# A two-layer hybrid decoder on eight cores: the first feed-forward moved three chunks ahead of the second, the second one's first weight conversions spread over two jobs, and the loads of job 0 in another order

## The chip, the cores and the metric

The program runs on all eight cores of one Trainium2 chip. Each core gets one sequence of the batch and computes it alone; nothing is exchanged. The metric is the device time of the slowest core in microseconds. Before the change three timed runs took 5249.94, 5449.08 and 5606.04 us (median 5449.08 us).

## What is computed

The reference runs two layers over x of 4096 rows by 1024 columns per core. One layer is

```
x += 0.5 * post1(SwiGLU_1(pre1(x)))                      # FFN1: 1024 -> 2 x 2816 -> 1024
x +=       post2(W_out . concat[gn(A), gn(B), gn(C)])     # mixer on pre2(x), one projection W_in feeds A, B, C
x += 0.5 * post3(SwiGLU_2(pre3(x)))                      # FFN2, weights of its own
```

pre, post and gn are RMS norms with gains. A is a gated linear recurrence behind a convolution of 4 taps, B is attention over a window of 128 keys with 8 query heads and 2 key heads, C is a gated convolution of 31 taps with a layer norm. A, B and C need state of the rows before; the feed-forwards need none. All weights arrive in f32 in HBM.

## The kernel before, in words

**Chunks, lanes, jobs, units.** The rows are cut into 8 chunks of 512 (TCH), and with two layers there are NP = 16 chunks p: 0 to 7 are layer 0 and 8 to 15 layer 1, which reads what layer 0 wrote to HBM (xs). A lane (p, 1) is FFN1 of a chunk, (p, 2) its FFN2. A lane has NU = 34 units: 22 of gate and up (16 matmuls of 128x512 each, lines L484 and L496) and 12 of down (L514, L527, L539; 176 matmuls in all), so 528 matmuls. LANES is the order of the lanes and JOBS the same with lanes 0 and 1 run as one job, unit by unit in turn. Before, the order is (0,1)+(1,1) as job 0, then (2,1), (0,2), (1,2), (3,1), (2,2), (4,1), (3,2) and so on to (15,1), (14,2), (15,2): job 30 is the last. UN gives the number n of each unit.

**The mixer.** The mixer of chunk k is cut into slots 0 to 62 (TensorE, ScalarE, VectorE, GpSimd and SyncE each have a part in a slot). MU(k, s) says behind which unit slot s stands. Mixers 0, 1 and 15 are put into 27 to 30 units, one job; mixers 2 to 14 have one slot per unit and run over two jobs: (k-1, 2), from unit 5 on, and the lane behind it. (k, 2) starts after that. Mixer k needs (k, 1) finished.

**Order.** Every engine walks the same list of units n with a program of its own, in order, and they meet in semaphores. At one n ScalarE does: squares of down outputs, conversions (CAST_AT), its mixer part, squares of rows for the next norm, the tanh of the gate, the softmax part. SyncE issues every DMA of the kernel: at one n the loads of weight slabs (FWL_AT, which wait until TensorE has read the slab that held the place), its mixer part, the transposes of normed rows (turn_rows), stores and loads of x, stores of converted slabs, loads of f32 pieces (stage). A wait of SyncE holds everything behind it.

**Weights.** A slab is 128 x 2048 bf16 (512 KB): 22 for gate/up and 12 for down in each FFN of each layer. Its f32 form is two pieces of 512 KB. cast(i) on ScalarE (L774 with a gain, L758 for down weights, L762 for W_out) turns the two pieces into a bf16 slab, which is then written to scratch HBM (store_slab) and later read back into the ring FW of NRING = 6 places. Kinds of conversion: "in" goes straight into the ring for a unit that is about to use it, "mx" into the mixer's ring MW, "bg" into one of two spare tiles ST[2], ST[3], from which it is stored. Before: job 0 makes its 34 slabs "in"; job 1 makes 12 "bg" (4 of W_out, 8 of FFN2's gate/up); job 2, which is (0, 2), makes the other 26 of FFN2 "in", while it runs; layer 1's 79 follow, one per 5 units, from UN[4,0]+3 on (the job of lane number 4).

**Rows.** Each norm of a row tile of 128 rows is four steps: ScalarE squares (L802), GpSimd takes the root (L1227, L1231), VectorE scales into XB (L993, two buffers), SyncE transposes by DMA into XNT[p % 3] (L1457). The tile for (p, 1) is X[p % 3], loaded a job before; X[p % 3] is free then, because chunk p-3 was finished two jobs before.

Of the kernel before, what the change touches and what calls it, by code (L numbers as in the profile page):

```python
# [19 lines left out]
NT = 4  # L20
# [45 lines left out]
UNITS = []  # L66
for _fs in JOBS:
    for _i in range(NU):
        UNITS += [(f, _i) for f in _fs]
# [113 lines left out]
for r in range(NU):  # L183
    u = slab_end(r - NRING) + 1 if r >= NRING else (0, 0, 1, 2, 3, 4)[r]
# [3 lines left out]
N_EARLY = 8  # L188
_b = 0
for key in [(nm, 0, 0) for nm in MKEYS[7:]] + [("gu2", 0, s) for s in range(N_EARLY)]:  # L190
    _cv.append((UN[2, 0] + 3 + (5 * _b) // 2, 2, key, "bg", _b))
    _b += 1
for r in range(2 * NU + N_EARLY, 3 * NU):
    _cv.append((slab_end(r - NRING) + 1, 0, slab_key(r), "in", r))
_u = UN[4, 0] + 3
# [10 lines left out]
STORE_AT = table()  # L206
STAGE_AT = table()

PIECES = []
HELD = []  # L210
_held = {}
for i, (u, key, kind, dst) in enumerate(CV):
    CAST_AT[u].append(i)
    if kind == "bg":
        PIECES.append((0, 1))
        STAGE_AT[u - (2 if u < UN[3, 0] else 4)].append(i)
        STORE_AT[u + 1].append(i)
    else:
        PIECES.append(((0, 1), (2, 3), (4, 5))[i % 3] if u < 48 else ((0, 1), (2, 3))[i % 2])
        STORE_AT[u].append(i)  # L220
    HELD.append(_held.get(PIECES[i]))
    _held[PIECES[i]] = i

NEXT_OF = {}
for i, (u, key, kind, dst) in enumerate(CV):
    if kind != "bg":
        if HELD[i] is None:
            STAGE_AT[0].append(i)
        elif CV[HELD[i]][2] == "bg" or CV[i - 1][2] == "bg":
            STAGE_AT[u - 3].append(i)  # L230
        else:
            NEXT_OF.setdefault(HELD[i], []).append(i)
# [40 lines left out]
def build():  # L273
# [9 lines left out]
    with ExitStack() as es:  # L283
# [91 lines left out]
        def cv_dest(i):  # L375
# [5 lines left out]
            return ST[2 + dst % 2][:].bitcast(BF16)  # L381
# [339 lines left out]
        def scalar_program(act):  # L721
# [21 lines left out]
            def cast(i):  # L743
# [5 lines left out]
                if kind == "bg" and i > 1 and CV[i - 2][2] == "bg":  # L749
                    wait_stored(act, i - 2)  # L750
# [42 lines left out]
            def row_square(p, stage, t):  # L793
                i = PN[p, stage, t]
                if stage == 1:
# [757 lines left out]
```

## Time and profile before

| | |
|---|---|
| timed runs | 5249.94, 5449.08, 5606.04 us |
| the profiled execution | 4839.16 us, span of its slowest core 4837.6 us (cores 4814.3 to 4837.6) |
| mean granted TensorE clock of that core | 0.981 |
| TensorE busy | 4556.3 us, 94% of the span |
| VectorE busy | 2970.1 us, 61% |
| ScalarE busy | 2046.9 us, 42% |
| DMA | 988.95 MB, mean 204 GB/s |

The table is of one execution, of the slowest core. Busy time of TensorE counts matmuls whose ends are modelled, so it can hide waits shorter than a matmul; the time from one job's first weight load of L484 to the next job's is the better measure, and the stretches below are cut there.

### The profile page before, as it was taken

What the parts mean: (1) busy time and instruction counts of PE and PEld (TensorE: products, weight loads), DVE (VectorE), ACT (ScalarE), POOL (GpSimd) and SP (SyncE); (2) the same over time, 40 slices, a digit from 0 to 9 for tenths busy, and PEclk for the clock granted to TensorE, in tenths of its full rate; (3) what the DMA queues carried; (4) which work ended last, traced back from release to release, by engine and by line L of the source; (5) the groups of instructions that cost most, each with busy time, mean ns of one, the idle gap of its engine ahead of it and who ended that gap; (6) DMA issues with size and microseconds to landing.
All of it is one profiled execution on the core that took longest, in us unless ns stands there. A gap on an engine that the chain in (4) does not pass through costs nothing.

```text
span 4837.6 us, 75448 instructions; the slowest of 8 cores (4814.3 to 4837.6 us)
## 1 busy us (share of the span) xinstructions
PE 4556.3 (94%) x22023; PEld 2088.6 (43%) x22468; DVE 2970.1 (61%) x4967; ACT 2046.9 (42%) x4305; POOL 499.9 (10%) x989
## 2 busy tenths in 40 slices
PE   4997869999999999999999999999999999999989
PEld 2443323444444444444444444444444444444434
DVE  2347555756667475674756667475766747576663
ACT  4655564544444454554433333333333333333431
POOL 0010101110011110011010011101001110100110
PEclk9999989999999999999999999999999999999999
DMA  8876767887878889897865566555555655555534
GB/s 241 285 236 206 212 214 226 258 234 229 256 227 253 234 228 255 243 272 227 249 195 171 170 180 191 167 179 168 167 178 172 194 170 174 165 166 166 163 92 165
DMA packets 594590, 988.95 MB, mean 204 GB/s; under 512 B 268200, under 2 KB 376976, under 8 KB 594192
## 3 DMA queue, kind: packets, MB, share of 16 engines
q1 hardware_dynamic: 594192, 984.10, 68.5%
q8 instruction: 193, 3.16, 0.3%
q14 instruction: 205, 1.68, 0.1%
HBM read 810.94 MB, written 114.29 MB: 191 GB/s over the span
## 4 chain that ended last, share of the span: by engine, by line
PE 72%; DVE 8%; issue 7%; DMA 5%; ACT 5%; SPq 2%; POOL 1%; DVEq 0%; ACTq 0%; POOLq 0%
PE ps L484 21%; PE ps L496 19%; PE ps L527 8%; PE ps L554 7%; PE ps L701 4%; PE ps L539 4%; PE ps L514 3%; DMA xnt<-xb 2%; DVE mf L1006 2%; DMA st<-ffn_w_down 2%; DMA st<-ffn_w_gu 1%; DVE x L984 1%; PE ps L651 1%; DVE t L961 1%; ACT fw L774 1%
## 5 line engine op out<-in xcount | busy, mean ns | idle before, releaser
L484 PE MATMUL ps<-xnt,fw 128*128 128x512 bf16 x5499 | 1352.5, 386 | 147.7 <-DVE t L961 90.7
L496 PE MATMUL ps<-xnt,fw 128*128 128x512 bf16 x5500 | 1331.2, 382 | 7.3 <-issue 0.2
L961 DVE SCALAR_TENSOR_TENSOR t<-t,ps 128x512 f32<-128x512 f32 x704 | 481.9, 685 | 720.2 <-ACT t L734 719.5
L484 PEld LDWEIGHTS ps<-xnt,fw 128*128 128x128 bf16 x5632 | 543.9, 99 | 806.3 <-issue 206.0
L734 ACT ACTIVATE t<-ps 128x512 f32<-128x512 f32 x704 | 417.0, 595 | 1058.3 <-PE ps L484 1025.7
L496 PEld LDWEIGHTS ps<-xnt,fw 128*128 128x128 bf16 x5632 | 556.1, 99 | 681.9 <-issue 30.8
L527 PE MATMUL ps<-fw,ht 128*128 128x512 bf16 x2912 | 654.8, 381 | 6.9 <-DVE t L961 3.0
L1006 DVE SCALAR_TENSOR_TENSOR mf<-cin,par,mf 128x512 f32<-128x512 bf16 x960 | 661.0, 743 | 0.0
L967 DVE TENSOR_TENSOR ht<-t,ps 128x512 bf16<-128x512 f32 x682 | 468.9, 687 | 167.4 <-PE ps L496 131.9
L527 PEld LDWEIGHTS ps<-fw,ht 128*128 128x128 bf16 x2976 | 291.2, 98 | 364.6 <-issue 27.0
L1227 POOL TENSOR_SCALAR sm<-sm 128x1 f32<-128x1 f32 x256 | 73.9, 289 | 3153.5 <-ACT xnt L802 1815.1
L554 PE MATMUL ps<-xnt,mw 128*128 128x512 bf16 x1630 | 378.4, 380 | 4.9 <-DMA xnt<-xb 3.1
L539 PE MATMUL ps<-fw,ht 128*128 128x512 bf16 x1457 | 332.3, 379 | 1.6
L975 DVE TENSOR_TENSOR t<-ps,gf 128x512 f32<-128x512 f32 x252 | 164.7, 684 | 232.8 <-ACT jk L790 232.4
L1231 POOL TENSOR_TENSOR sm<-sm,nh 128x1 f32<-128x1 f32 x448 | 295.3, 659 | 67.9 <-POOL sm L1229 1.3
L802 ACT ACTIVATE xnt<-x 128x1024 bf16<-128x1024 f32 x192 | 201.4, 1050 | 186.3 <-DVE x L1156 164.2
L790 ACT ACTIVATE jk<-ps 128x512 bf16<-128x512 f32 x256 | 150.8, 591 | 277.1 <-PE ps L539 276.1
L554 PEld LDWEIGHTS ps<-xnt,mw 128*128 128x128 bf16 x1664 | 163.0, 98 | 200.6 <-issue 6.5
L993 DVE TENSOR_SCALAR xb<-x,sm 128x1024 bf16<-128x1024 f32 x192 | 142.1, 748 | 175.0 <-POOL sm L1231 91.3
L514 PE MATMUL ps<-fw,ht 128*128 128x512 bf16 x977 | 222.4, 381 | 15.6 <-DVE t L975 14.9
L1148 DVE TENSOR_TENSOR mf<-ps,gmx 128x512 f32<-128x512 f32 x128 | 85.6, 687 | 241.1 <-ACT mf L918 241.1
L539 PEld LDWEIGHTS ps<-fw,ht 128*128 128x128 bf16 x1488 | 145.6, 98 | 180.6 <-issue 9.1
(160 smaller groups left out, 3791.4 us busy)
## 6 DMA issues: line engine op xcount, KB each, us to landing
fw<-scr_gu SPq DMA_DIRECT2D x646, 512.0 KB, 5.5
fw<-scr_dn SPq DMA_DIRECT2D x290, 512.0 KB, 4.4
st<-ffn_w_gu SPq DMA_DIRECT2D x160, 512.0 KB, 7.9
st<-ffn_w_down SPq DMA_DIRECT2D x76, 512.0 KB, 7.6
scr_gu<-st SPq DMA_DIRECT2D x52, 512.0 KB, 6.1
mw<-scr_w SPq DMA_DIRECT2D x48, 512.0 KB, 3.7
scr_gu<-fw SPq DMA_DIRECT2D x36, 512.0 KB, 5.9
x<-x SPq DMA_DIRECT2D x32, 512.0 KB, 10.7
```

The lines of the kernel that those rows point to most:

```text
L484: ins = pe.matmul(bank(bg), w[:, kc * 256 + (j % 2) * 128:kc * 256 + (j % 2) * 128 + 128], xnt[:, kc, :], start=kc == 0, stop=kc == 7)
L496: ins = pe.matmul(bank(bg + 1), w[:, kc * 256 + (j % 2) * 128:kc * 256 + (j % 2) * 128 + 128], xnt[:, kc, :], start=kc == 0, stop=kc == 7)
L514: ins = pe.matmul(bank(fbank(f) + t), ht(f)[:, 4 * qq + jl, t * 128:(t + 1) * 128], w[:, jl * 512:(jl + 1) * 512], start=qq == 0 and jl == ...
L527: ins = pe.matmul(bank(fbank(f) + t), ht(f)[:, 4 * q + jl, t * 128:(t + 1) * 128], w[:, jl * 512:(jl + 1) * 512], start=q == 0 and jl == 0 ...
L539: ins = pe.matmul(bank(fbank(f) + t), ht(f)[:, j, t * 128:(t + 1) * 128], w[:, (j % 4) * 512:(j % 4 + 1) * 512], start=False, stop=j == 21)
L554: ins = pe.matmul(bank(b), w[:, kc * 256 + c * 128:kc * 256 + c * 128 + 128], xnt[:, kc, :], start=kc == 0, stop=kc == 7)
L734: return act.activation(out, in_, func, **kw)
L802: act.activation(junk, xrow(p, t).rearrange("p (a b) -> p a b", a=8), AF.Square, scale=1.0 / 32.0, accum_out=sm(i % 8)).then_inc(s.psq, 1)
L961: dve.scalar_tensor_tensor(tt, tt, 1.0, bank(fbank(f) + 2 * (j % 2)), ALU.add, ALU.mult).then_inc(s.q, 1)
L967: dve.tensor_tensor(ht(f)[:, j, :], tanh_tile(f, j)[:], bank(fbank(f) + 2 * (j % 2) + 1), ALU.mult).then_inc(s.h, 1)
L1006: dve.scalar_tensor_tensor(YC[:, cc, :], CIN[:, cc, i:i + TCH], par(l, "ccw", cc * 31 + i), YC[:, cc, :], ALU.mult, ALU.add).then_inc(s.ta ...
L1231: return pool.tensor_tensor(out, tmp, NH[:], ALU.pow)
```

## The change

LANES now puts (k+3, 1) behind (k, 2): (0,1)+(1,1), (2,1), (0,2), (3,1), (1,2), (4,1), ... (12,2), (15,1), (13,2), (14,2), (15,2). The three tiles X[p % 3] and XNT[p % 3] are then still in use by chunk p-3 when the first norm of chunk p is made: its rows are read through the one tile ST[3] (load_xt), 128 at a time, and x itself is loaded later, in units 3 to 9 of (p, 1). Mixers 1 to 11 and 15 have one slot per unit over two jobs, mixers 12, 13 and 14 get 44 to 45 units each, mixer 0 keeps its 29. In job 0 lane 0 runs two units ahead of lane 1. All of FFN2's conversions are "bg": 26 in job 1 (one per 1.25 units) and 12 in job 2 (one per 1.5 units). They have one spare tile, ST[2], where there were two. Pieces are staged one by one, as each is free. In job 0 the first weight pieces and the first transposes are issued before chunk 1 of x, and the small parameters at n = 8 (were n = 2), their preparation at n = 20 (was n = 4).

```
-LANES = [(0, 1), (1, 1), (2, 1), (0, 2), (1, 2)]
-for _k in range(2, 15):
-    LANES += [(_k + 1, 1), (_k, 2)]
-LANES.append((15, 2))
+LANES = [(0, 1), (1, 1), (2, 1)]
+for _k in range(NP):
+    LANES.append((_k, 2))
+    if _k + 3 < NP:
+        LANES.append((_k + 3, 1))
...
+UNITS = [(0, 0), (0, 1)]
+for _i in range(NU):
+    UNITS += [(1, _i)] + ([(0, _i + 2)] if _i + 2 < NU else [])
...
+MBASE = {0: (UN[2, 0] + 3, 29)}
+for _k in range(1, 12):
+    MBASE[_k] = (UN[LANE[_k - 1, 2], 0] + 5, LAST_SLOT)
+for _k in range(12, 15):
+    MBASE[_k] = (MBASE[11][0] + 64 + 45 * (_k - 12), 44)
+MBASE[15] = (UN[LANE[13, 2], 0] + 5, LAST_SLOT)
...
-            _pn.append((UN[JOBS[m][-1], 22 + 2 * _t if m else 26 + _t], 0, _t, (_p, 1, _t)))
+            _pn.append((UN[1, 28 + _t] if _p == 2 else UN[LANE[_p - 3, 2], 22 + 3 * _t], 0, _t, (_p, 1, _t)))
...
-    _cv.append((UN[2, 0] + 3 + (5 * _b) // 2, 2, key, "bg", _b))
...
-for r in range(2 * NU + N_EARLY, 3 * NU):
-    _cv.append((slab_end(r - NRING) + 1, 0, slab_key(r), "in", r))
+for b, key in enumerate([(nm, 0, 0) for nm in MKEYS[7:]] + [("gu2", 0, s) for s in range(22)]):
+    _cv.append((UN[2, 0] + 1 + (5 * b) // 4, 2, key, "bg", 0))
+for b in range(12):
+    _cv.append((UN[3, 0] + 1 + (3 * b) // 2, 2, ("dn2", 0, b), "bg", 0))
...
-            return ST[2 + dst % 2][:].bitcast(BF16)
+            return ST[2][:].bitcast(BF16)
...
-                if kind == "bg" and i > 1 and CV[i - 2][2] == "bg":
-                    wait_stored(act, i - 2)
+                if kind == "bg":
+                    if CV[i - 1][2] == "bg":
+                        wait_stored(act, i - 1)
+                    else:
+                        act.wait_ge(s.cast, 2 * i)
...
-                if stage == 1:
+                if stage == 1 and p >= 3:
+                    act.wait_ge(s.xt, 16 * (4 * (p - 3) + t + 1))
+                    act.wait_ge(s.u_mm, GU[LANE[p - 3, 2], NJ - 1] + 1)
...
+            def load_xt(p, t):
...
+                if p > 3 or t > 0:
+                    sp.wait_ge(s.pxb, PN[(p, 1, t - 1) if t else (p - 1, 1, 3)] + 1)
...
+                sp.dma_start(ST[3][:], src[r0:r0 + 128, :]).then_inc(s.xt, 16)
...
+                    u = UN[LANE[p - 3, 2], 18] if t == 0 else UN[LANE[p - 3, 2], 20 + 3 * t]
+                    xt_at.setdefault(u, []).append((p, t))
...
+                for e, (p, st, t) in enumerate(PXB_AT[n]):
                     turn_rows(p, st, t)
+                    if n == 0 and e == 3:
+                        for tt in range(NT):
+                            load_x(1, tt)
+                        for i, h in NEXT_OF[None][4:]:
+                            stage(i, h)
+                for p, t in xt_at.get(n, ()):
+                    load_xt(p, t)
...
-                if n == 2:
+                if n == 8:
                     late_params()
```

## Rows read from the trace of the kernel before

**Rows 1.** The page, part 1: busy us (share of the span) x instructions.

```profile
PE 4556.3 (94%) x22023; PEld 2088.6 (43%) x22468; DVE 2970.1 (61%) x4967; ACT 2046.9 (42%) x4305; POOL 499.9 (10%) x989
```

**Rows 2.** Busy time by stretch: length, busy (instructions) per engine, PEclk, DMA share, GB/s.

```profile
39.50:301.80 262.30, 233.82 (x1035) 104.36 (x1057) 79.48 (x137) 152.22 (x329) 9.66 (x19) 0.95 0.86 264
301.80:525.40 223.60, 178.78 (x862) 80.51 (x877) 150.78 (x257) 120.18 (x257) 28.46 (x62) 0.93 0.67 205
525.40:775.90 250.50, 191.12 (x860) 84.04 (x877) 142.50 (x244) 146.30 (x301) 20.16 (x42) 0.87 0.69 211
...
2520.00:2803.90 283.90, 280.26 (x1378) 129.46 (x1405) 186.34 (x317) 100.19 (x209) 31.22 (x62) 1.00 0.59 175
...
3655.40:3800.20 144.80, 143.11 (x669) 65.74 (x682) 100.03 (x146) 54.24 (x92) 17.23 (x29) 1.00 0.55 164
...
4508.10:4713.10 205.00, 177.68 (x861) 80.72 (x877) 144.49 (x248) 83.20 (x169) 22.56 (x47) 0.93 0.40 119
```

**Rows 3.** Waits of TensorE in 0:302: who waited for whom, us, times, longest.

```profile
PE ps L484 <- DMA xnt<-xb: 25.3, 2, 22.6
PE ps L484 <- DVE t L961: 19.6, 1, 19.6
```

**Rows 4.** The same view, 302:776.

```profile
PE ps L484 <- DVE t L961: 35.6, 12, 7.5
```

**Rows 5.** Timeline, 0:100: start, us, engine line op tiles, [idle before <-releaser].

```profile
17.23 1.40 DVE L993 TENSOR_SCALAR xb<-x,sm 128x1024 bf16<-128x1024 f32 x2
...
20.25 25.74 SPq L1457 DMA_TRANSPOSE xnt<-xb  x8
30.09 1.06 ACT L802 ACTIVATE xnt<-x 128x1024 bf16<-128x1024 f32 x1 [4.58 <-DMA x<-x]
...
39.55 3.57 PE L484 MATMUL ps<-xnt,fw 128*128 128x512 bf16 x8 [22.62 <-DMA xnt<-xb]
...
48.11 3.33 PE L484 MATMUL ps<-xnt,fw 128*128 128x512 bf16 x8 [2.65 <-DMA xnt<-xb]
...
59.91 3.65 SPq L1322 DMA_DIRECT2D par<-attn_sinks  x2
...
75.35 0.43 SPq L1334 DMA_DIRECT2D gmx<-mix_post_g  x1
...
93.44 3.57 PE L484 MATMUL ps<-xnt,fw 128*128 128x512 bf16 x8 [19.56 <-DVE t L961]
```

**Rows 6.** The DMA view, 302:525: totals, then issues, KB each, median us to landing.

```profile
DMA packets 33628, 45.60 MB, mean 204 GB/s; under 512 B 16128, under 2 KB 24320, under 8 KB 33611
...
scr_gu<-st SPq DMA_DIRECT2D x8, 512.0 KB, 5.6
```

**Rows 7.** Groups by line, ScalarE, 302:525 and then 525:776.

```profile
L774 ACT ACTIVATE st<-st,par 128x256 bf16<-128x256 f32 x64 | 26.4, 502 | 1.5 <-DMA st<-ffn_w_gu 1.4
...
L758 ACT ACTIVATE fw<-st 128x1024 bf16<-128x1024 f32 (+1 forms) x24 | 23.3, 989 | 22.1 <-DMA st<-ffn_w_down 19.3 <-PE ps L527 2.7
```

**Rows 8.** Timeline at the end of lane (10, 2), per engine.

```profile
3471.48 1.89 PE L484 MATMUL ps<-xnt,fw 128*128 128x512 bf16 x8
...
3474.93 5.34 PE L527 MATMUL ps<-fw,ht 128*128 128x512 bf16 x23
...
3477.54 1.04 ACT L802 ACTIVATE xnt<-x 128x1024 bf16<-128x1024 f32 x1
...
3479.91 0.75 DVE L993 TENSOR_SCALAR xb<-x,sm 128x1024 bf16<-128x1024 f32 x1 [0.91 <-POOL sm L1231]
...
3516.61 1.67 PE L484 MATMUL ps<-xnt,fw 128*128 128x512 bf16 x7
```

**Rows 9.** The DMA view, 1200:2380.

```profile
fw<-scr_dn SPq DMA_DIRECT2D x80, 512.0 KB, 5.3
...
x<-x SPq DMA_DIRECT2D x12, 512.0 KB, 11.5
```

**Rows 10.** The DMA view, 2380:4838.

```profile
x<-xs SPq DMA_DIRECT2D x28, 512.0 KB, 5.8
...
xnt<-xb SPq DMA_TRANSPOSE x96, 3.3
```

More of the change, by code:

```diff
@@ L64 @@
 NU = 34
[L66 to L69, printed above, removed]
+UNITS = [(0, 0), (0, 1)]
+for _i in range(NU):
+    UNITS += [(1, _i)] + ([(0, _i + 2)] if _i + 2 < NU else [])
+for _fs in JOBS[1:]:
+    UNITS += [(_fs[0], _i) for _i in range(NU)]
 UN = {fi: n for n, fi in enumerate(UNITS)}
@@ L205 @@
 CAST_AT = table()
-STORE_AT = table()
-STAGE_AT = table()
+for i, c in enumerate(CV):
+    CAST_AT[c[0]].append(i)
 PIECES = []
-HELD = []
+HELD = {}
+NEXT_OF = {}
 _held = {}
+_n = 0
 for i, (u, key, kind, dst) in enumerate(CV):
-    CAST_AT[u].append(i)
     if kind == "bg":
-        PIECES.append((0, 1))
-        STAGE_AT[u - (2 if u < UN[3, 0] else 4)].append(i)
-        STORE_AT[u + 1].append(i)
-    else:
[L219 to L232, printed above, removed]
+        ring = (0, 1, 3) if u < UN[3, 14] else (0, 1)
+        PIECES.append((ring[_n % len(ring)], ring[(_n + 1) % len(ring)]))
+        _n += 2
+    else:
+        PIECES.append(((0, 1), (2, 3), (4, 5))[i % 3] if u < 50 else ((0, 1), (2, 3))[i % 2])
+    for h, sl in enumerate(PIECES[i]):
+        HELD[i, h] = _held.get(sl)
+        NEXT_OF.setdefault(HELD[i, h], []).append((i, h))
+        _held[sl] = (i, h)
+LAST3 = _held[3]
 def stage_slots(i):
@@ L356, in xrow, with nrow @@
             return v if hh is None else v[:, hh * 512:(hh + 1) * 512]
+        def nrow(p, stage, t):
+            return ST[3][:] if stage == 1 and p >= 3 else xrow(p, t)
         def par(l, name, i=0, n=1):
@@ L1460, in sync_program @@
             for p in range(2, NP):
-                u = 30 if p == 2 else UN[LANE[1, 2], 6] if p == 3 else UN[LANE[p - 1, 1], 6]
+                u = 30 if p == 2 else UN[LANE[p, 1], 3]
                 for t in range(NT):
                     x_at.setdefault(u + 2 * t, []).append((p, t))
+            xt_at = {}
+            for p in range(3, NP):
+                for t in range(NT):
+                    u = UN[LANE[p - 3, 2], 18] if t == 0 else UN[LANE[p - 3, 2], 20 + 3 * t]
+                    xt_at.setdefault(u, []).append((p, t))
             gf_at = {UN[JOBS[m][0], 2]: m for m in range(1, len(JOBS))}
@@ L1469, in sync_program @@
             params()
-            for i in STAGE_AT[0][:2]:
-                stage(i)
-            for t in range(NT):
-                load_x(1, t)
-            for i in STAGE_AT[0][2:]:
-                stage(i)
+            for i, h in NEXT_OF[None][:4]:
+                stage(i, h)
             for n in range(NN):
@@ L1499, in sync_program @@
                     vec(GF, "ffn1_post_g" if LANES[f][1] == 1 else "ffn2_post_g", LANES[f][0] // 8, s.gf)
[L1500 removed]
+                for i in CAST_AT[n]:
+                    for h in range(2):
+                        for nx in NEXT_OF.get((i, h), ()):
+                            stage(*nx)
                     store_slab(i)
[L1502 to L1507 removed]
+                if n == 8:
                     late_params()
```

124 lines of the change are left out of this document (54 added, 70 removed).

## The prediction

> **What bounds it now.** I read the busy shares first. TensorE is busy 94% of the span [rows 1], so it is the bound, and only time in which it waits can be won. A warm matmul takes 0.2156 us: 16 of them stand between 3471.48 and 3474.93 [rows 8]. A lane of 528 is then 113.8 us. A pair of jobs with one mixer, undisturbed, takes 283.9 us [rows 2]; without its two lanes (227.7) the mixer costs 56.2 us. With these two prices the stretches show where time is lost [rows 2]: job 0 takes 262.3 for 227.7 (34.6 lost, and 39.5 before it starts), job 1 223.6 for 170.0 (53.6), job 2 250.5 for 170.0 (80.5), job 29 with mixer 15 squeezed into it 205.0 for 170.0 (35.0). The view of waits splits job 0's loss: 19.6 us once before L484 and 25.3 for transposed rows, 22.6 of them the start [rows 3]. In jobs 1 and 2 L484 waits 35.6 us for VectorE [rows 4], which waits for tanh on ScalarE behind conversions, and the granted clock is 0.93 and 0.87 [rows 2]. Undisturbed pairs show 1.00. That is what the change can reach.
>
> **The start.** The timeline [rows 5] shows VectorE scaling the first rows at 17.23, but their transposes issued at 20.25 only, behind chunk 1 of x and its pieces, and SyncE is at these eight until 46; the first FFN matmul is at 39.55, the second unit at 48.11. After the change the transposes go out as rows are scaled, about 18; two rounds through XB's two buffers (scale 0.7, issue 1.2, landing 3.3 [rows 10]) give a start near 27. Units 0 and 1 both need chunk 0 alone. But chunk 1 is asked for only then, about 24. It was squared from 30.09 on [rows 5]; now about 36, and with four squares of 1.04 and two rounds of transposes unit 2 starts near 47, where unit 1 stood at 48.1. That is one unit (3.45) and 1 us: 4.5. Then the stall that ends at 93.44: SyncE issues small parameters from 59.91 to 75.35, 15.4 us in which no piece of weight goes out, and ScalarE's preparation waits for them. At n = 8 the same 15.4 us have cover: slabs up to the eleventh are staged, and the next is needed at unit 19, 11 units or 38 us later. So the 19.6 us go. Together 24; I take **-20**, as job 0 already moves 264 GB/s at a DMA share of 0.86 [rows 2]. Ends: 0 (the transfers bind) and -32 (the start gives its 12.5 us in full).
>
> **Job 1.** It gets 26 conversions where it had 12. A conversion is eight L774, 26.4/8 = 3.3 us [rows 7]; and with one spare tile the next may not write before the store of the last has landed. The store is issued behind two pieces on SyncE (about 0.9 for the three), and lands after 5.6 us [rows 6]. Cycle: 3.3 + 0.9 + 5.6 = 9.8 us. 25 cycles are 245 us; a first unit (6.6) and the 1.75 behind the last conversion (11.5) make 263. ScalarE is in order, so tanh and the mixer stand behind that wait, and TensorE behind them: it is no longer hidden. In four units of mixer 0 SyncE waits for attention rows that ScalarE makes only after its conversion, with the store behind: 4 us each by the look of the softmax chain, an estimate, 16 in all. I take 279, **+56**. Ends: store landing in 3 us, the size of the transposes' 3.3 [rows 10], gives 7.2 a cycle, 214, which hides beside the mixer (0); landing in 8.7 gives 12.9, 357 with the 16, +133. Bytes: 45.6 MB before [rows 6], 14 more conversions at 1.5 MB make 66.6 MB; over 279 us 239 GB/s, below job 0's 264, so transfers do not bind before the store's latency does.
> The Trainium skill (Trainium Kernel Development and Optimization, Best Practices) tells to double-buffer so that DMA overlaps compute; one spare tile for two is the opposite, and job 1 is where the trace will tell. The skill's DMA: Bandwidth & Descriptors (Anatomy of one DMA) fits a transfer, on the GpSimd path, as 2.0 us plus bytes over 436e3: 3.2 us for 512 KB. By that estimate the cycle is 7.4 us and job 1 costs nothing more; the trace's 5.6 speaks against it.
>
> **Job 2 and the jobs behind it.** Before: job 2, 250.5; 13 pairs from 775.9 to 4508.1; job 29, 205.0; the last job. After: one pair (jobs 2 and 3 with mixer 1), ten pairs, four jobs with mixers 12 to 14, one pair (mixer 15), the last job. The ten pairs and the last job are the same work as before and cancel; ten pairs end at 3655.4. Left before: 250.5 + 852.7 + 205.0 = 1308.2. After: the first pair 283.9, plus 18 because 12 conversions (two L758 of 0.99, so 2.0 + 0.9 + 5.6 = 8.5 us each, 102 us) fill its first 18 units, which take about 5 us each undisturbed: 302. Four jobs and three mixers are 4 x 113.8 + 3 x 56.2 = 623.8; at 44 units for 60 slots the squeeze costs something: at 27 units it cost 35.0 for one mixer [rows 2], at 60 nothing, 44 is in the half of the way and waits grow at the end, so 4 each, 636 (ends 624 and 660). The last pair 283.9. Sum 1222, which is **-86**.
>
> **The rows of chunk p through one tile.** 13 chunks (3 to 15), always just before (p, 1). The square of tile 0 needs (p-3, 2)'s last gate matmul; in the trace the lane's down part starts at 3474.93, the square of the next norm at 3477.54 (behind a mixer part), scaling ends at 3480.7, and the next lane starts at 3516.6 [rows 8]. From square to scaled is 3.1 us. With one tile each of three more rows waits for the scale before it, is loaded (L), squared, rooted and scaled: L + 3.3. The last transpose lands at 3480.7 + 3(L + 3.3) + 3.4 = 3494.0 + 3L. TensorE waits if L is over 7.5. In layer 1 L is 5.8 [rows 10]: hidden. In layer 0 while conversions run it is 11.5 at the old place [rows 9], which would cost 12 us; but the new loads stand beside down slabs, which land in 5.3 [rows 9], so I take 9 for chunks 3 to 7, 4.5 us each, **+22** (ends 0 and 60). Transposes can't start before the end of the gate part, so there is no gain here. The second load of x waits for chunk p-3's store, nine units before anyone needs x: nothing. The extra 26 MB are under 3% of all: nothing. If that cover fails, SyncE's slab loads behind the wait are next.
>
> **Sum.** -20 + 56 - 86 + 22 = -28 us on 4839.16 us (span 4837.6, 1.6 around it): 4811, or 0.6% less. The three timed runs stand 8 to 16% above the profiled execution, which its trace can't explain, so I carry the share: 5449 x 0.994 = 5417.
>
> **Rivals.**
> - **The stores do not hold ScalarE.** They land in 3 to 4 us, or tanh has enough lead; job 1 stays at 224, and the row chain is hidden. For it: TensorE idles 20% of job 1 before [rows 2], so there is room. Against: 5.6 measured with less traffic [rows 6]. -20 - 86 = -106, and up to -140 if job 1 loses some of its 53.6: 4715, -2.5%, 5311 on the runs' scale. Faster. Chance 0.27. (The 3.2 us worked out from the Trainium skill's DMA page, DMA: Bandwidth & Descriptors, would mean this case.)
> - **The single row tile becomes the bound** at every (p, 1). For it: x lands in 11.5 us [rows 9]; five engines' queues are in the chain. Against: 5.8 in layer 1. It decides from L over 7.5, by 3 us per us of L; at L = 11.5 in all 13 places it is 156 instead of 22, and with that the sum is +106: 4945, +2.2%, 5569. Slower. Chance 0.11.
> - **Job 1 at the upper end** (landing 8.7): +133 for +56, sum +49, 4888, within 2%. Chance 0.12.
> - **The change does not reach its place:** what is lost in jobs 1 and 2 is the low clock after short waits, not the conversions, so the same loss comes back in other units. Of the 80.5 of job 2 half stays: sum +12, within 2%. Chance 0.1.
> - My forecast: 0.4.
>
> **Numbers.** 2% of 4839 is 97 us, about what a measurement of this kernel can tell from no change. Faster by more: the first rival, 0.27 (a fifth of it falls within 2%, some of the forecast's lower end replaces it). Slower by more: 0.12. Within: 0.61. The range: on the profiled execution 4715 to 4905, which is 5311 to 5524 on the runs' scale. The runs before scatter by -199 and +157 around their median; of a median of three I allow half: 5225 to 5590.
>
> **What would show it.** The first FFN matmul near 27 and no wait over 5 us before L484 until 100: the start. In job 1, ScalarE idle before L774 and L762 with the landing of scr_gu from st as releaser, about 5 us times 25: the stores; its length 279. Job 2 near 157 and no clock below 0.95 in it. Before the first L484 of (p, 1) a wait for transposed rows of 3 to 6 us for chunks 3 to 7 and none later. Jobs 24 to 27 in 636 us together. The prediction is wrong if job 1 is below 235 or above 320, if (p, 1) waits over 8 us in layer 1, or if the mixers at 44 units lose as much each as mixer 15 did.

## The result, and the profile after

The change made the kernel slower: 1.026 times the time before, with a 95% interval of 1.021 to 1.031. The median of six runs is 5305.95 us, against 5209.37 us for the kernel before in the same sessions. The forecast was 5417 us and 0.6% less, so the time lies in the range (5225 to 5590), but the sign is wrong. That it lies in the range is luck: on the scale of the profiled execution the range was 4715 to 4905, and the fastest of the six executions of the changed kernel took 4953.95 us, where the kernel before has 4840.08 (1.024 times). The runs scatter because the cores of one die often ran at a lower granted clock than the others; the ratio leaves those runs out, and the stretches below are read on cores that were not disturbed in them.

The profiled execution of the changed kernel took 5044.48 us. Spans and granted clocks of its cores, from the view of the cores:

```profile
core 0: 5043.0 us, clock 0.951
...
core 4: 4916.7 us, clock 0.977
...
die 0 (median of its cores): 4987.3 us, clock 0.955
die 1 (median of its cores): 4926.5 us, clock 0.976
```

I read core 4, as in [rows 2]. It takes 4916.7 us against the 4837.6 before: 79.1 more. Before the change it was the slowest of its die, so I set the medians of cores 4 to 7 beside it in the table: 4926.5 us for 4827.7, 98.9 more. Its stretches, cut where jobs end (start:end, length, busy time and instructions of PE, PEld, DVE, ACT and POOL, the granted clock, the DMA share, GB/s):

```profile
28.90:287.20 258.30, 236.41 (x1056) 104.82 (x1057) 80.79 (x138) 155.64 (x336) 15.29 (x31) 0.95 0.92 281
287.20:613.60 326.40, 200.74 (x878) 86.07 (x877) 147.57 (x251) 162.32 (x365) 22.77 (x50) 0.82 0.68 210
613.60:789.60 176.00, 153.44 (x682) 67.32 (x683) 101.35 (x147) 73.44 (x117) 17.35 (x32) 0.94 0.78 250
789.60:930.20 140.60, 138.21 (x724) 63.72 (x723) 86.28 (x166) 66.34 (x171) 14.56 (x32) 1.00 0.83 246
930.20:3797.90 2867.70, 2821.30 (x14039) 1295.88 (x14040) 1853.25 (x3087) 1192.86 (x2510) 288.49 (x610) 1.00 0.73 219
3797.90:4509.10 711.20, 635.06 (x3159) 288.29 (x3158) 469.25 (x796) 263.93 (x545) 74.77 (x151) 0.97 0.50 155
4509.10:4793.70 284.60, 283.09 (x1403) 130.04 (x1404) 183.26 (x306) 95.42 (x199) 25.02 (x53) 0.99 0.52 159
4793.70:4916.70 123.00, 114.34 (x530) 51.67 (x528) 46.71 (x70) 20.61 (x41) 6.96 (x12) 0.98 0.51 163
```

In order these are job 0, job 1, job 2, job 3, the ten pairs of jobs 4 to 23, the four jobs 24 to 27 with mixers 12 to 14, the last pair, and the last job. Against the prediction's own terms:

| part | measured on core 4 | medians of cores 4 to 7 | predicted |
|---|---|---|---|
| start and job 0 | ends at 287.2 for 301.8: -14.6 | -11.4 | -20 |
| job 1 | 326.4 for 223.6: +102.8 | +101.0 | +56 (279) |
| jobs 2, 3, 24 to 29, for 1308.2 | 316.6 + 711.2 + 284.6 = 1312.4: +4.2 | +7.3 | -86 (302 + 636 + 283.9) |
| ten pairs, with the row chain | 2867.7 for 2879.5: -11.8 | +3.7 | +22 |
| last job | 123.0 for 124.5: -1.5 | -1.5 | 0 |
| sum | +79.1 | +98.9 | -28 |

Where the two columns differ, a single core misleads. Job 0 ends at 286.4 to 295.8 on these four cores (296.1 to 304.5 before), and the ten pairs took 2862.4 to 2870.9 on the other three before the change.

Two terms decide: job 1 is 47 us over its forecast, and jobs 24 to 27 are 75 over theirs (87.4 us above the undisturbed 623.8, which is 29 for each of three mixers, where 4 was forecast). ScalarE's waits in jobs 1 and 2 (287 to 790), from the view of waits (line, released by what, us in all, times, longest):

```profile
ACT st L778 <- DMA scr_gu<-st: 104.3, 19, 9.3
ACT st L762 <- DMA scr_dn<-st: 67.0, 11, 11.2
ACT st L766 <- DMA scr_w<-st: 30.9, 3, 12.5
```

ScalarE stands for 202 us in all before a conversion because the store of the last one has not landed. The timeline shows the cycle (start, duration, engine, line, operation, idle before and its releaser), ScalarE first, then SyncE's queue:

```profile
352.73 3.30 ACT L778 ACTIVATE st<-st,par 128x256 bf16<-128x256 f32 x8 [3.17 <-DMA scr_w<-st]
364.25 3.30 ACT L778 ACTIVATE st<-st,par 128x256 bf16<-128x256 f32 x8 [5.44 <-DMA scr_gu<-st]
374.50 3.30 ACT L778 ACTIVATE st<-st,par 128x256 bf16<-128x256 f32 x8 [4.81 <-DMA scr_gu<-st]
385.07 3.30 ACT L778 ACTIVATE st<-st,par 128x256 bf16<-128x256 f32 x8 [4.42 <-DMA scr_gu<-st]
396.72 3.31 ACT L778 ACTIVATE st<-st,par 128x256 bf16<-128x256 f32 x8 [4.78 <-DMA scr_gu<-st]
...
354.52 1.98 SPq L1407 DMA_DIRECT2D st<-ffn_w_gu  x2
356.65 0.39 SPq L1414 DMA_DIRECT2D scr_gu<-st  x1
```

From 352.73 to 396.72 there are four cycles of 11.0 us on average; the forecast was 9.8. The first conversion ends at 356.03, the store goes out at 356.65 behind two pieces of the weight, and the next conversion starts at 364.25, 7.6 us after that issue. The whole job, with its attention units, comes to 326.4/26 = 12.6 us per conversion. The DMA view of job 1 has the landing of the stores:

```profile
scr_gu<-st SPq DMA_DIRECT2D x22, 512.0 KB, 6.6
```

TensorE waits for what stands behind ScalarE, in job 1 (287.2 to 613.6):

```profile
PE ps L652 <- ACT pb L935: 33.5, 6, 13.0
PE ps L485 <- DVE t L968: 20.4, 6, 6.1
PE ps L555 <- ACT mf L735: 19.9, 2, 15.6
```

The squeezed mixers at the end have other waits; TensorE, 3798 to 4509:

```profile
PE ps L652 <- ACT pb L935: 20.4, 3, 10.9
PE ps L485 <- DVE t L968: 19.2, 9, 5.4
PE ps L665 <- DVE ptp L1048: 13.0, 11, 2.0
PE ps L528 <- DVE t L968: 4.8, 2, 3.5
```

Softmax stages of the mixer (L652, L665) hold TensorE 33.4 us, the lane's gating on VectorE (L485, L528) 24.0.

### The profile page after: what moved, and what is told of

Read it like the earlier page. It is cut to its first block, busy times and chain, and to the rows that moved or that the text cites. A ratio compares the mean times of both kernels' runs of the same rounds, so it can differ in the third digit from the quotient of the medians.

```text
span 5043.0 us, 75920 instructions; the slowest of 8 cores (4916.7 to 5043.0 us)
## 1 busy us (share of the span) xinstructions
PE 4669.4 (93%) x22024; PEld 2116.5 (42%) x22468; DVE 2976.1 (59%) x4967; ACT 2041.5 (40%) x4305; POOL 470.7 (9%) x989
## 4 chain that ended last, share of the span: by engine, by line
PE 71%; DMA 10%; DVE 5%; issue 5%; ACT 4%; SPq 2%; POOL 1%; DVEq 0%; ACTq 0%; POOLq 0%
PE ps L485 21%; PE ps L497 20%; PE ps L528 9%; PE ps L555 6%; PE ps L702 4%; PE ps L540 4%; PE ps L515 3%; DMA scr_gu<-st 3%; DMA xnt<-xb 2%; DMA scr_dn<-st 1%; ACT st L778 1%; SPq L1468 1%; PE ps L652 1%; DMA st<-x 1%; DVE mf L1014 1%
## 5 line engine op out<-in xcount | busy, mean ns | idle before, releaser
L485 PE MATMUL ps<-xnt,fw 128*128 128x512 bf16 x5495 | 1382.7, 393 | 164.5 <-DVE t L968 82.9
L497 PE MATMUL ps<-xnt,fw 128*128 128x512 bf16 x5507 | 1359.9, 388 | 7.3 <-DVE t L968 0.2
L485 PEld LDWEIGHTS ps<-xnt,fw 128*128 128x128 bf16 x5632 | 550.2, 100 | 844.1 <-issue 312.5
L497 PEld LDWEIGHTS ps<-xnt,fw 128*128 128x128 bf16 x5632 | 562.8, 100 | 704.1 <-issue 122.5
L528 PE MATMUL ps<-fw,ht 128*128 128x512 bf16 x2910 | 681.7, 392 | 16.9 <-DVE t L968 12.7
L528 PEld LDWEIGHTS ps<-fw,ht 128*128 128x128 bf16 x2976 | 297.4, 100 | 394.3 <-issue 104.5
L540 PE MATMUL ps<-fw,ht 128*128 128x512 bf16 x1452 | 340.0, 386 | 2.1
L778 ACT ACTIVATE st<-st,par 128x256 bf16<-128x256 f32 x584 | 240.4, 497 | 110.4 <-DMA scr_gu<-st 107.7
L515 PE MATMUL ps<-fw,ht 128*128 128x512 bf16 x977 | 228.3, 390 | 20.7 <-DVE t L982 19.8
L809 ACT ACTIVATE xnt<-x 128x1024 bf16<-128x1024 f32 x140 | 147.2, 1053 | 192.4 <-DVE x L1164 161.9
```

Source lines behind the costliest of these rows:

```text
L485: ins = pe.matmul(bank(bg), w[:, kc * 256 + (j % 2) * 128:kc * 256 + (j % 2) * 128 + 128], xnt[:, kc, :], start=kc == 0, stop=kc == 7)
L497: ins = pe.matmul(bank(bg + 1), w[:, kc * 256 + (j % 2) * 128:kc * 256 + (j % 2) * 128 + 128], xnt[:, kc, :], start=kc == 0, stop=kc == 7)
L515: ins = pe.matmul(bank(fbank(f) + t), ht(f)[:, 4 * qq + jl, t * 128:(t + 1) * 128], w[:, jl * 512:(jl + 1) * 512], start=qq == 0 and jl == ...
L528: ins = pe.matmul(bank(fbank(f) + t), ht(f)[:, 4 * q + jl, t * 128:(t + 1) * 128], w[:, jl * 512:(jl + 1) * 512], start=q == 0 and jl == 0 ...
L540: ins = pe.matmul(bank(fbank(f) + t), ht(f)[:, j, t * 128:(t + 1) * 128], w[:, (j % 4) * 512:(j % 4 + 1) * 512], start=False, stop=j == 21)
L778: ins = act.activation(oo, ii, AF.Copy, scale=par(l, gain, kc))
```

## The experiments

Each edit is made to the changed kernel, unless another is named. Spans are of the core read.

### Job 1: does the one spare tile hold it?

**Two spare tiles.** Pieces of weight come through ST[0] and ST[1], converted slabs leave from ST[2] and ST[3] in turn, and each conversion waits only for the last store of its own tile.

```
-  _cv.append((UN[2, 0] + 1 + (5 * b) // 4, 2, key, "bg", 0))
+  _cv.append((UN[2, 0] + 1 + (5 * b) // 4, 2, key, "bg", b % 2))
...
-  ring = (0, 1, 3) if u < UN[3, 14] else (0, 1)
+  ring = (0, 1)
...
-  return ST[2][:].bitcast(BF16)
+  return ST[2 + dst][:].bitcast(BF16)
...
```

> The changed kernel with two spare tiles (ST[2], ST[3]) for the conversions of jobs 1 and 2, as the kernel before had, and the pieces staged in ST[0], ST[1] alone. Theory S (ScalarE waits for the store of the one spare tile): its wait before conversions on scr_gu<-st and scr_w<-st (135 us in job 1 of the changed kernel) falls below 30 us and job 1 falls from 326 to 235-260 us. Rival L (the pieces' loads and ScalarE's own work bind the rate of 26 conversions): with only two places for pieces the wait moves to st<-ffn_w_gu and job 1 stays at 300 us or more. Rival T (the bytes of 26 conversions bind): job 1 stays near 320 with either tile.

Core 0 (4862.3 us), job 1 by the view of stretches, and ScalarE's waits in it:

```profile
289.40:557.90 268.50, 186.28 (x862) 82.47 (x877) 147.20 (x250) 163.89 (x366) 23.59 (x51) 0.87 0.82 255
...
ACT st L779 <- DMA st<-ffn_w_gu: 55.9, 25, 6.2
ACT st L767 <- DMA st<-w_out: 22.6, 4, 10.1
```

Job 1 falls by 57.9 us, to 268.5, and no wait for a store is left; what remains is for pieces that come in, 78.5 us in the two lines, and the ring of pieces did lose a tile. That is 8 us above the expected range's end: the wait moved to the pieces, as the rival for loads said, but the job is far below its 300.

**One tile, stored in halves.** The half that is converted is stored at once, ahead of the next pieces on SyncE, and its place is free when that half has landed.

```
+  if h == 0:
+      wait_first_half(act, i - 1)
...
+  def store_half(i, h):
+      n = cv_width(i) // 2
+      sp.wait_ge(s.cast, 2 * i + h + 1)
...
+      sp.dma_start(scr[CV[i][1]][:, h * n:(h + 1) * n], cv_dest(i)[:, h * 1024:h * 1024 + n]).then_inc(sig, 16)
...
```

> The changed kernel with one spare tile, stored in two halves, each as soon as it is converted; a half waits for its own store alone. Theory S: the store's landing then runs beside the other half's conversion, the cycle falls from 12.5 to about 8-9.5 us, job 1 from 326 to 245-280 us. Rival H (ScalarE is held by its own place in the order of units, not by the landing): job 1 stays above 310.

Core 3 (4852.2 us), the same two views:

```profile
282.20:549.50 267.30, 192.22 (x878) 83.46 (x877) 146.97 (x250) 163.99 (x365) 23.50 (x52) 0.84 0.83 256
...
ACT st L789 <- DMA scr_gu<-st: 43.3, 24, 4.8
ACT st L777 <- DMA scr_w<-st: 22.6, 6, 9.8
```

The wait is still for stores, but shorter, and the job gains 59.1 us with no tile more. The path of the store made the wait, and not the bytes: the stretch's rate rises from 210 to 256 GB/s. The edit does two things, it halves the store and it puts it ahead of the pieces, and no run separates them.

**Fewer per unit.** All 38 conversions stand 1.6 units apart, over jobs 1 and 2.

```
-  _cv.append((UN[2, 0] + 1 + (5 * b) // 4, 2, key, "bg", 0))
+  _cv.append((UN[2, 0] + 1 + (8 * b) // 5, 2, key, "bg", 0))
-  _cv.append((UN[3, 0] + 1 + (3 * b) // 2, 2, ("dn2", 0, b), "bg", 0))
+  _cv.append((UN[2, 0] + 1 + (8 * (26 + b)) // 5, 2, ("dn2", 0, b), "bg", 0))
```

> The changed kernel with one spare tile, and the same 38 conversions evenly, one per 1.6 units over jobs 1 and 2 (21 in job 1, 17 in job 2) instead of 26 and 12. Theory S: a conversion holds ScalarE for one store cycle of about 12 us whatever its place, so job 1 falls to about 270-285 and job 2 rises from 176 to 190-205; together 502 falls to 470-485. If only the packing counts (a slot's chain is long enough to hide a cycle at 1.6 units): together 430-445. Rival T (bytes): together unchanged at 502.

Core 7 (4892.5 us): job 1 takes 280.6, job 2 196.4, together 477.1 where they took 502.4. The gain is 25 us. All three figures lie where the theory of the store cycle put them, and not at 430 to 445, where the packing alone would have.

### Jobs 24 to 27: what does a squeezed mixer cost, and why?

**All mixers evenly.** Mixers 1 to 15 at one slot in each unit, begun 63.25 units apart, so that none is squeezed and each begins elsewhere in the lanes.

```
-  for _k in range(1, 12): MBASE[_k] = (UN[LANE[_k - 1, 2], 0] + 5, LAST_SLOT)
-  for _k in range(12, 15): MBASE[_k] = (MBASE[11][0] + 64 + 45 * (_k - 12), 44)
+  for _k in range(1, 16):
+      MBASE[_k] = (UN[3, 0] + 5 + (253 * (_k - 1)) // 4, LAST_SLOT)
```

> The changed kernel with mixers 1 to 15 all at one slot per unit, begun 63.25 units after one another, none squeezed. Theory Q (squeezing mixers 12 to 14 to 44 units costs 29 us each): jobs 24 to 27 fall from 711 us by 75-90, the whole by 70-90 us. Rival P (the late lanes' own order or their granted clock costs it): jobs 24 to 30 together stay within 20 us of 1119.

Core 4 (4917.3 us), jobs 4 to 23 and jobs 24 to 27:

```profile
920.10:3907.70 2987.60, 2880.42 (x14324) 1318.18 (x14322) 1939.88 (x3245) 1284.38 (x2639) 307.10 (x625) 0.99 0.70 212
3907.70:4502.60 594.90, 581.47 (x2874) 265.97 (x2875) 382.01 (x635) 220.09 (x448) 65.72 (x131) 0.99 0.57 175
```

The last jobs gain 116 us and the ten pairs lose 120; the span is the same, where 70 to 90 us less were expected. Part of it is mixer work that moved (TensorE is busy 59 us more in the pairs, 54 less behind them). The rest is waiting: in the pairs it grows from 46.4 to 107.2 us, 6 for each of ten pairs, and in jobs 24 to 27 it falls from 76.1 to 13.4. The waits that grew are for the softmax and for the gating of the lane, in TensorE's waits over 920 to 3908:

```profile
PE ps L482 <- DVE t L965: 39.6, 40, 3.0
PE ps L662 <- DVE ptp L1045: 36.5, 19, 4.9
```

So avoiding the squeeze by a shift is no gain: mixers that start at another unit of the lane each time wait more, too. Why they do was not tested.

**The same 48 units saved otherwise.** Mixers 12, 13 and 14 get 52, 52 and 28 units, not 44 each.

```
-      MBASE[_k] = (MBASE[11][0] + 64 + 45 * (_k - 12), 44)
+  for _k, _b, _w in ((12, 64, 52), (13, 117, 52), (14, 170, 28)):
+      MBASE[_k] = (MBASE[11][0] + _b, _w)
```

> The changed kernel with mixers 12, 13, 14 at 52, 52 and 28 units instead of 44, 44, 44: as many units are saved in all. If the cost is per doubled unit (linear in the units saved, as 29 us for 16 units), jobs 24 to 27 stay at 700-720 us. If it grows faster with density (what my prediction assumed), 52 units cost 5 each and 28 units 33: 665-675. If it is a fixed cost of any squeeze: 700-710.

Core 1 (4908.0 us): jobs 24 to 27 take 707.2 us, 83.4 above 623.8. If the cost grew faster than the units saved, as my forecast assumed, gentle squeezes for two mixers should have been nearly free; it is the same as with 44 each. A cost that goes with the units saved fits: 83.4/48 = 1.7 us for each, and 87.4/48 = 1.8 in the changed kernel. So does a fixed cost for each squeezed mixer (700 to 710 expected); the run with two squeezed mixers, further down, speaks against that one.

**Which slots share a unit.** Two kernels of the same length of mixer: in one, the light slots (0 to 13 in pairs, 48 to 60 in fours) share units and the heavy ones have each their own, in the other the heavy ones share.

```
...
 light: base + (s // 2 if s < 14 else s - 7 if s < 48 else 41 + (s - 48) // 4)
 heavy: base + (s if s < 14 else 14 + (s - 14) // 2 if s < 48 else s - 17)
...
```

> The changed kernel with mixers 12 to 14 still in 45 units each, but doubled only where VectorE is light: slots 0 to 13 two per unit, 14 to 47 one per unit, 48 to 60 four per unit. Theory D (a squeeze costs because VectorE, which takes 3.4 to 4.8 us in a unit of 3.3 to 4.8 us in slots 14 to 47, cannot take two of them in a unit): jobs 24 to 27 fall from 711 us to 640-665. Rival C (every doubled unit costs, the chain of a slot through four engines being as long as a unit): 700 us or more.

> The opposite of the run before: slots 0 to 13 one per unit, 14 to 47 two per unit, 48 to 60 one per unit. Theory D: jobs 24 to 27 rise from 711 us to 740-780. Rival C (number of doubled units, 17 here as 16 in the changed kernel): 705-720.

Jobs 24 to 27 take 676.8 (core 4, 4909.5 us) and 702.5 (core 4). With the light slots doubled 34 us are won, of which 6.5 are lost in jobs 28 and 29 (291.1 for 284.6); with the heavy ones doubled 9, and 1.6 more behind them. Which slots share a unit makes 26 us between the two kernels in jobs 24 to 27 and 18 with jobs 28 and 29, so the layout matters, but 53 of the 87 us stay in the better one. The first kernel lies between what the two theories expected. The second lies far below the 740 of the load theory, which is refuted as it stood, and just below the rival's 705 to 720.

**In phase, and sharper.** Mixers 12 and 14 in 28 units, 13 in 60, all at unit 5 of a lane.

```
-      MBASE[_k] = (MBASE[11][0] + 64 + 45 * (_k - 12), 44)
+  MBASE[12] = (UN[LANE[11, 2], 0] + 5, 28)
+  MBASE[13] = (UN[LANE[14, 1], 0] + 5, LAST_SLOT)
+  MBASE[14] = (UN[LANE[15, 1], 0] + 5, 28)
```

> The changed kernel with mixer 12 squeezed into 28 units of job 24, mixer 13 at one slot per unit over jobs 25 and 26, mixer 14 in 28 units of job 27; all three begin at unit 5 of a job, where the changed kernel begins them at units 1, 12 and 23. Two theories of the 29 us that each squeezed mixer costs. Phase and doubling both count (unsqueezed mixers out of phase cost 9 each in the run with uniform mixers): here only two are doubled, in phase, as mixer 15 before (35 us), so jobs 24 to 27 take 623.8 + 70 = 694 us. Only the number of units saved counts: 711 stays. A value of 685-700 speaks for the first, 705-720 for the second.

Core 7 (4936.7 us), the three stretches of one, two and one job:

```profile
3800.90:4020.30 219.40, 178.40 (x878) 80.15 (x877) 144.20 (x247) 86.04 (x176) 22.89 (x51) 0.93 0.44 134
4020.30:4313.00 292.70, 283.59 (x1404) 130.03 (x1404) 190.67 (x318) 100.44 (x212) 37.66 (x71) 0.99 0.59 179
4313.00:4528.90 215.90, 180.25 (x876) 80.74 (x876) 134.93 (x233) 77.10 (x158) 12.40 (x29) 0.91 0.42 134
```

728.0 us (728 to 735 on the eight cores), above both expectations. The loss is 104.2 for 64 units saved, 1.6 for each. So a fixed cost for each squeezed mixer is out (two at 29 would make 682), and being in phase does not help. The units saved order the three layouts, but they are not a price that holds everywhere: mixer 15 of the kernel before, in the job that lost 35.0 [rows 2], did 62 slots in 27 units, 1.0 for each of 35, and with the light slots doubled it is 53.0/48 = 1.1, or 1.2 with what moves into jobs 28 and 29.

**Is it VectorE?** The depthwise taps of mixers 12 to 14 work on 64 of 512 columns, so their results are not computed in full; everything else stays.

```
+  w = 64 if 12 <= k < 15 else TCH
...
-  dve.scalar_tensor_tensor(YC[:, cc, :], CIN[:, cc, i:i + TCH], ...)
+  dve.scalar_tensor_tensor(YC[:, cc, 0:w], CIN[:, cc, i:i + w], ...)
```

> The changed kernel with the 62 tap instructions of mixers 12, 13 and 14 on 64 columns instead of 512: seven eighths of the convolution of 31 taps are left out in these three mixers (its output there is not the reference's), the order and all waits stay. That takes about 0.55 us from each of 62 instructions, 34 us of VectorE per mixer. Theory D (VectorE is what a squeezed mixer runs out of): jobs 24 to 27 fall from 711 us to 640-665. Rival C (the chain of waits from engine to engine in a doubled unit, whatever VectorE's load): they stay at 695 or more.

Core 4 (4893.3 us), the stretch, and TensorE's waits in it:

```profile
3795.80:4485.40 689.60, 627.60 (x3096) 288.89 (x3156) 385.29 (x796) 264.24 (x545) 67.60 (x150) 0.97 0.52 160
...
PE ps L652 <- ACT pb L935: 20.4, 3, 10.9
PE ps L665 <- DVE ptp L1049: 13.0, 11, 2.0
PE ps L485 <- DVE t L968: 7.4, 4, 2.3
```

84.0 us of VectorE's work are gone (469.25 to 385.29), and the stretch is 21.6 us shorter. The wait of the lane for VectorE falls from 19.2 to 7.4; the two softmax waits are the same to the tenth. The 689.6 lie far from the 640 to 665 of the load theory and a little below the 695 of its rival. VectorE's load is a quarter of the 87.4. The rest I read as the length of the mixer's chain from engine to engine, since the waits that stay are those, but nothing here shortens that chain alone: it is argued, not shown.

### The start: what removed the stall?

**Parameters early again.** The parameters' loads at n = 2 and their preparation at n = 4, as before the change.

```
-  if n == 20:   (twice)
+  if n == 4:
-  if n == 8:
+  if n == 2:
```

> The changed kernel with the small parameters at n = 2 and their preparation at n = 4 again, as before; the rest of the new order of loads stays. If these caused the stall of 19.6 us before L484 in the kernel before, it is back: a wait of 12-22 us before the gate matmuls between 60 and 100 us, and job 0 ends 8-15 us later than 287. If the stall came from the weights' transfers it stays away and job 0 ends within 3 us of 287.

Job 0 ends at 297.4, 289.2, 305.6 and 292.1 on cores 4 to 7, where the changed kernel's ends at 287.2, 295.8, 295.8 and 286.4. TensorE's waits up to 290 on core 5:

```profile
PE ps L497 <- ACT fw L778: 6.8, 1, 6.8
...
PE ps L485 <- DVE t L968: 2.8, 1, 2.8
```

No wait of 19.6 us comes back. The medians differ by 3.3 us, less than cores of one kernel do, and far less than the 8 to 15 that were expected if the parameters had made the stall.

**The old order of chunk 1's loads as well.**

```
+  for tt in range(NT):
+      load_x(1, tt)
+  for i, h in NEXT_OF[None][4:]:
+      stage(i, h)       (ahead of the transposes, not behind)
...
```

> The changed kernel with the parameters early (n = 2 and 4) and chunk 1 of x asked for ahead of the transposes, both as before; what stays of the new start is lane 0 two units ahead and the pieces staged one by one. With the parameters early alone job 0 ended at 289-292 us. If the new place of chunk 1's loads is what took the start forward, the first FFN matmul is back at 37-40 us and job 0 ends at 298-302 with a long wait near 90 us. If the lead of lane 0 and the staging by pieces are what removed the stall, the first matmul is later but job 0 ends below 295 and no wait exceeds 10 us.

Core 5: the first FFN matmul is back at 39.3 us (28.9 in the changed kernel), job 0 ends at 287.1 (285.1 to 302.1 on cores 2 to 5), and there is no wait over 10 us behind the start. So the order of loads does move the start by 10 us, and the stall is gone without either edit; what is left of the change there is the lead of the first lane and the staging of pieces one by one. Which of these removed it was not separated. And 10 us of earlier start are hardly seen at the end of job 0, whose median here is 293.2. Its stretch after the change moves 281 GB/s at a DMA share of 0.92; I read that as a job bound by its transfers, which an early start does not bring sooner, but no run takes transfers away to show it.

### The new order of lanes by itself

**The old lanes.** The order of lanes, the widths of mixers and the source of the rows as before, with the conversions, the parameters and the loads of job 0 of the changed kernel.

```
+  LANES = [(0, 1), (1, 1), (2, 1), (0, 2), (1, 2)]
+  for _k in range(2, 15):
+      LANES += [(_k + 1, 1), (_k, 2)]
...
+  MBASE = {0: (UN[2, 0] + 3, 29), 1: (UN[3, 0] + 2, 29), 15: (UN[LANE[14, 2], 0] + 5, 27)}
...
```

> The changed kernel with the lanes in the old order (FFN1 one chunk ahead), rows from x itself, and the old widths of the mixers (mixers 1 and 15 in one job, none of 12 to 14 squeezed). Job 1 keeps its 26 conversions with one spare tile: 320-330 us. If three chunks ahead is neutral (it saves the squeezes of mixers 1 and 15 and pays three others), the span of an undisturbed core stays at 4900-4930. If it is what costs, 4870 or less; if it gains, 4940 or more.

Core 5 (4897.8 us): job 1 325.3, job 2 232.6, and job 29 with mixer 15 squeezed into it 212.1. Against 4916.7 the span is 19 us shorter, a little below the 4900 from which the first theory called the order neutral; the eight cores span 4892.7 to 4916.7, most of them inside it. So the three-ahead order brings nothing, and costs some 20 us. With 325.3 in job 1 for 326.4, the term of that job belongs to the conversions, whatever the order of lanes. Job 29, with mixer 15 squeezed by 33 units, loses 42.1 us of its 170.0, 1.3 for each.

**The old lanes, with half stores and the wider spacing.**

```
  (on the kernel of the old lanes)
...
+  store_half(i, h)
...
-  _cv.append((UN[2, 0] + 1 + (5 * b) // 4, 2, key, "bg", 0))
+  _cv.append((UN[2, 0] + 1 + (8 * b) // 5, 2, key, "bg", 0))
```

> The run before it, with half stores and the 38 conversions evenly at 1.6 units. Job 0 ends near 285, job 1 250-265 us, job 2 (12 fewer transfers a unit than in job 1, but mixer 1 squeezed) 205-225, jobs 3 to 30 as in the kernel before (4062): 4800-4835, a ratio to the kernel before of 0.992-1.0. If the gain of the new start does not survive beside it: above 4840.

Core 0 (4827.8 us) has jobs 1 and 2 at 253.0 and 234.6, the first as expected, the second over the 205 to 225; the cores span 4827.3 to 4857.2, before 4814.3 to 4837.6. Its two fastest executions took 4858.7 and 4856.9 us, the fastest of the kernel before 4844.77 in the same session: no gain over it.

### All three remedies

**Half stores, the wider spacing, light slots doubled,** in three rounds and again in five.

```
+  return base + (s // 2 if s < 14 else s - 7 if s < 48 else 41 + (s - 48) // 4)
...
+  _cv.append((UN[2, 0] + 1 + (8 * b) // 5, 2, key, "bg", 0))
...
+  store_half(i, h)
...
```

> The changed kernel with half stores, 38 conversions evenly at 1.6 units, and mixers 12 to 14 doubled only where VectorE is light. If the two causes add: jobs 1 and 2 together 415-440 us (502 in the changed kernel), jobs 24 to 27 640-665, the span of an undisturbed core 4916 - 75 - 55 = about 4785 (4750-4820), a ratio to the kernel before of 0.985-0.995. If either cause is wrong the span stays above 4850.

Cores 2 to 5 ran job 0 at a mean granted clock of 0.80 to 0.81 here and took 289 to 293 us for it; the other four took 256 to 262, and lost more than that in jobs 28 to 30. So no span of this execution is a measure of the edit, and the next expectation is wrong where it says that every core was slow in job 0. Jobs 1 and 2 take 255.0 + 178.1 = 433.1 on core 2, as expected, and jobs 24 to 27 677.9, not as expected.

> The kernel of the run with all three edits again: its profiled execution had a mean granted clock of 0.81 in all of job 0 on every core, which made job 0 289 us where the others took 255. With a job 0 of 255-258 the span of an undisturbed core should be 4815-4830, 0-0.5% below the kernel before; if something in this kernel itself holds job 0, it is 289 again and the span above 4850.

The ratio to the kernel before is 1.003, interval 1.0012 to 1.0048, so these edits take back 2.3 of the 2.6%, and the kernel before is still the faster, although 0 to 0.5% below it had been expected. Job 0 takes 254.7 to 267.2 us on the eight cores, so nothing in this kernel holds it. Core 0 (4806.9 us), jobs 1, 2, and 24 to 27:

```profile
285.90:536.80 250.90, 187.19 (x878) 82.62 (x876) 151.70 (x258) 147.91 (x326) 26.23 (x56) 0.87 0.78 242
536.80:712.00 175.20, 153.44 (x682) 67.67 (x682) 96.63 (x141) 90.54 (x154) 10.41 (x26) 0.93 0.98 295
3721.60:4394.70 673.10, 627.30 (x3158) 286.84 (x3156) 466.26 (x793) 263.35 (x544) 72.02 (x149) 0.98 0.52 163
```

Job 1 is 75.5 us shorter than after the change, and jobs 24 to 27 are 38.1 shorter; 49.3 us of the squeeze remain there, and jobs 28 and 29 take 289.1 for 284.6.

## Why the prediction was wrong, by its steps

- **Job 1, term mis-sized.** The mechanism is the one forecast: the store of the one spare tile holds ScalarE. It is shown by two tiles (326.4 to 268.5) and by half stores (to 267.3). The size was not: the sum put the cycle at 9.8 us with a landing of 5.6 from [rows 6], where stores were less often and less loaded. The cycle is 11.0 us in the steady part, and the job 326.4, above the 320 that the prediction named as its own refutation. The error is +47: 25 cycles at 11.0 for 9.8 are 30 of it, and the other 17 are not split. Rival three, the upper end of job 1 with a landing of 8.7 (+133), was too high and nearer than my value was: +103 lies between. The Trainium skill's rule on double-buffering (Trainium Kernel Development and Optimization, Best Practices) is borne out: a second tile is worth 58 us here. The 3.2 us estimated for 512 KB from the Trainium skill's fit for the GpSimd path (DMA: Bandwidth & Descriptors, Anatomy of one DMA) do not hold for these stores of SyncE: their median landing in job 1 is 6.6 us. The rival built on short stores fell with it.
- **The squeezed mixers, the step that failed.** "At 27 units it cost 35.0 for one mixer [rows 2], at 60 nothing, 44 is in the half of the way and waits grow at the end, so 4 each" assumed that the cost is curved. In three layouts it goes with the units saved, 1.6 to 1.8 us each: 29 a mixer for 16 units, 75 us more than forecast. Why a saved unit costs that is only in part known: VectorE's load is a quarter of it, which slots share a unit sets up to 28 us of it, and the rest stays open. The straight line between the two points of [rows 2] (35.0 for 35 units, nothing for none) gives 16 for each mixer, which would have been nearer. A count of saved units warns, too: the stretches of this term held mixers 1 and 15 before, which did 62 slots in 30 and 27 units and saved 32 + 35 = 67; now they hold mixers 12 to 14, which save 48 (the last slot is number 60 now). The change takes 19 saved units away, and the forecast priced it as if nearly all had gone. The prediction's last line named this as a way to be wrong ("lose as much each as mixer 15 did": 29 against 35), but no rival did, and it had no chance of its own.
- **The first pair, 316.6 for 302.** The 67.0 us of ScalarE's waits for scr_dn are the reason offered: the cycle of the second weights is longer than the 8.5 us of the sum. Job 2 takes 176.0 us, where I had written 157. With two tiles it takes 171.7 and with half stores 168.2, so the store makes 4 to 8 of the 14.6 us on the cores read; no run took these conversions away alone. The clock in job 2 is 0.94, not the 0.95 I asked for.
- **The row chain, +22, appeared at less than half its size.** TensorE's waits for transposed rows in the ten pairs, after the change (930 to 3798) and before it (1000 to 4000):

```profile
PE ps L485 <- DMA xnt<-xb: 10.4, 4, 4.6
...
PE ps L484 <- DMA xnt<-xb: 7.4, 3, 6.3
```

  After the change three of them stand before (4, 1), (5, 1) and (7, 1), with 3.5, 1.4 and 4.6 us, and on none of the cores 4 to 7 is one over 1.1 us in layer 1: the layer and the kind of wait that the prediction named, at three chunks, not five. Before the change they stood before (3, 2), (4, 2) and (6, 2), so the new cost takes the place of an old one, which the sum left out; the ten pairs are 3.7 us longer by the medians. The value for L was too high: the rows for the square landed in 5.5 us (the stretch to 2250) for the 9 that I took. And the threshold of 7.5 was wrong, since TensorE waits with L below it: the last three loads go out 11 us apart, where the sum had L + 3.3 = 8.8. Rival two, the single tile as bound, is out.
- **The start, -14.6 for -20.** The first matmul stands at 28.9 (27 forecast) and unit 2 at 49.6 (47): right within 3 us. The stall went, too, but not by the cause I gave, since it stays away with the parameters back at n = 2. Of the 24 us worked out, 9 did not reach the end of job 0 on core 4 and 13 by the medians; that its transfers took them, as the first end of that term said they could, is argued and not shown.
- **Rival four** (the loss comes back as low clock) is not what happened. Job 1's granted clock is 0.82, but when only the stores are changed the job becomes 58 us shorter and the clock rises to 0.84 and 0.87: the waits were the cause that could be taken away.

## To carry to other kernels

Price a hand-made schedule that is squeezed by the units it saves, in a straight line and with a range, here 1.0 to 1.8 us for each, and count saved units before and after: a cost spread over more stages does not vanish. Read a stretch on several cores before you believe a difference of ten microseconds. A conversion that leaves through one buffer costs its own time plus the whole path of its store, with all that its queue issues ahead; store first, in halves, and prefetch after, before you look for a second buffer. And measure landings under the load that the change will make, not under the one before it.

## What the runs showed of the hardware

- The 512 KB store took 5.6 us from issue to landing before [rows 6], 6.6 as the median in job 1 after at nearly the same rate (210 for 205 GB/s); in the timeline 7.6 us pass from an issue behind two 512 KB loads to the next conversion's start.
- In one stretch the same kind of load landed in very different times: rows for the square (st from x) in 5.5 us and the chunk's x (x from x) in 12.5, medians of 20 each, both 512 KB from SyncE's queue.
- In one execution cores 2 to 5 had a mean granted clock of 0.80 to 0.81 in job 0 and took 289 to 293 us for it, while the other two cores of each die had 0.94 to 0.96 and took 256 to 262.
